# First group of a trunk kernel: write-backs begun by ScalarE at first use, sample parts last in an FFN column pair

**Profile.** The page is one execution under the profiler, slowest core; times in us unless marked ns, Lnnn a source line. Parts: engine busy times, 40 slices in busy tenths (PEclk is TensorE's granted clock), DMA queues, the critical chain, the costliest instruction groups (busy, mean ns, idle before and its releaser), DMA issues.

```text
span 4480.7 us, 73361 instructions; the slowest of 8 cores (4464.3 to 4480.7 us)
## 1 busy us (share of the span) xinstructions
PE 4172.3 (93%) x22842; PEld 2006.3 (45%) x22842; DVE 2717.3 (61%) x3609; ACT 1848.9 (41%) x3377; POOL 968.7 (22%) x1246
## 2 busy tenths in 40 slices
PE   6899897799889999989999999989999999999998
PEld 3454443444444444444444444444444444444444
DVE  2647574636666656665656747665656647666657
ACT  3225354324444335442445326442445326342444
POOL 0002330101421005310242004210142005310053
PEclk9999998899999999999999999999999999999999
DMA  8468453358454322213234122212234222212221
GB/s 158 118 146 177 91 129 71 85 132 181 99 129 128 90 96 90 73 47 98 99 106 142 55 104 90 74 38 81 98 106 131 69 95 87 81 42 76 101 88 62
DMA packets 114529, 443.92 MB, mean 99 GB/s; under 512 B 21386, under 2 KB 31154, under 8 KB 91058
## 3 DMA queue, kind: packets, MB, share of 16 engines
q0 software_dynamic: 65552, 295.98, 25.7%
q1 hardware_dynamic: 48610, 143.25, 9.6%
HBM read 429.55 MB, written 95.62 MB: 117 GB/s over the span
## 4 chain that ended last, share of the span: by engine, by line
PE 74%; DVE 10%; issue 7%; DMA 4%; ACT 3%; SPq 1%; DVEq 0%; POOL 0%; ACTq 0%; POOLq 0%
PE ps L646 48%; PE ps L816 12%; PE ps L670 8%; PE ps L799 2%; DVE tw L1487 1%; DVE x_tok L1190 1%; PE ps L692 1%; DVE tb L1256 1%; DMA wr<-wpk 1%; DVE x_tok L1467 1%; DMA ar<-wdk 1%; DVE tw L1303 1%; DVE gvst L1289 1%; PE ps L619 1%; ACT tb L966 1%
## 5 line engine op out<-in xcount | busy, mean ns | idle before, releaser
L646 PE MATMUL ps<-xT,wr 128*128 128x512 bf16 (+1 forms) x12816 | 2652.2, 364 | 99.1 <-ACT xT L933 36.2
L646 PEld LDWEIGHTS ps<-xT,wr 128*128 128x128 bf16 x12816 | 1200.1, 99 | 1455.3 <-issue 162.4
L1066 ACT ACTIVATE tw<-ps,prm 128x1024 f32<-128x1024 f32 (+1 forms) x448 | 457.9, 1023 | 655.4 <-PE ps L646 655.4
L816 PE MATMUL ps<-ar 128*128 128x512 bf16 x2904 | 646.1, 383 | 21.8 <-ACT stg L1023 17.1
L1487 DVE SCALAR_TENSOR_TENSOR tw<-ps,prm,tw 128x1023 f32<-128x1023 f32 (+1 forms) x448 | 471.4, 1052 | 302.4 <-ACT fcl L1082 137.3
L1036 ACT ACTIVATE tb<-ps,prm 128x1024 bf16<-128x1024 f32 (+1 forms) x200 | 216.0, 1080 | 707.3 <-PE ps L646 707.2
L1596 POOL TENSOR_TENSOR ar<-tw 128x1024 bf16<-128x1024 f32 (+1 forms) x224 | 423.6, 1893 | 374.6 <-ACT tw L1097 200.6
L1489 DVE SCALAR_TENSOR_TENSOR tw<-ps,prm,tw 128x1022 f32<-128x1022 f32 (+1 forms) x448 | 471.8, 1053 | 48.9 <-DVE tw L1487 2.7
L816 PEld LDWEIGHTS ps<-ar 128*128 128x128 bf16 x2904 | 284.6, 99 | 363.1 <-issue 37.2
L1553 POOL DMA_DIRECT2D wr<-wscr x198 | 110.2, 557 | 1527.6 <-PE ps L670 712.0
L1428 DVE TENSOR_TENSOR tw<-ps,tb 128x1024 f32<-128x1024 f32 (+1 forms) x136 | 158.0, 1162 | 372.8 <-PE ps L670 372.5
(11 more groups left out here) (165 smaller groups left out, 3216.5 us busy)
## 6 DMA issues: line engine op xcount, KB each, us to landing
wr<-wscr POOLq DMA_DIRECT2D x108, 1024.0 KB, 5.3
wr<-wscr POOLq DMA_DIRECT2D x72, 768.0 KB, 4.8
wr<-wpk POOLq DMA_DIRECT2D x36, 1024.0 KB, 10.7
wscr<-wr SPq DMA_DIRECT2D x36, 1024.0 KB, 5.8
wr<-wpk POOLq DMA_DIRECT2D x24, 768.0 KB, 8.3
wscr<-wr SPq DMA_DIRECT2D x24, 768.0 KB, 3.3
ar<-wdscr POOLq DMA_DIRECT2D x12, 1536.0 KB, 8.3
x_tok<-xp SPq DMA_DIRECT2D x32, 512.0 KB, 4.9
```

The costliest lines, as they stand in the source:

```text
L646: r = e.matmul(ps[:, b + h // 512, 0:m], lhsT=W[:, kc, c0:c0 + 128], rhs=self.xT[:, kc, t0 + h:t0 + h + m], start=(kc == 0), stop=(kc == 7))
L816: r = e.matmul(ps[:, b + ch, :], lhsT=self.ar[:, 11 + jl, t * 128:(t + 1) * 128], rhs=self.ar[:, jl, ch * 512:(ch + 1) * 512], start=(jl = ...
L1066: e.activation(c, P, AF.Identity, bias=self.p_fcb(l, col), scale=self.p_fcw(l, 2, col)).then_inc(*sg("act_up").up(s))
```

**Timings so far.**

- median of 3 runs: 4487.41 us (4487.07 to 4550.16)
- the profiled execution: 4482.26 us, span 4480.7 us
- PE / DVE / ACT / POOL busy: 93% / 61% / 41% / 22% of the span
- spans of the 8 cores: 4464.3 to 4480.7 us

**Computes.**

```python
for l in range(2):
    h = x @ w_in[l]             # q, k, v | gu, gv | sb, sc, sh
    attn = window_attention(q, k, v)
    gm   = gu * (tril(W_s) @ LN(gv) + b_s)
    scv  = sb * dwconv3(sc * sh)
    mix  = sum_i(sigmoid(x @ w_gate + b_gate)_i * (branch_i @ p_i)) @ w_o
    x = LayerNorm(ALPHA * x + mix)
    a, g = split(dwconv3(x @ w_up, past) + b)      # 2 x 2816 columns
    x = LayerNorm(ALPHA * x + (silu(g) * a) @ w_down)
```

**Change tried.** In the first group the write-back of a piece becomes a step of its own (`wback`), put right behind the first step that uses the piece, and ScalarE begins it instead of SyncE. The write-back of w_down (`wdb`) becomes a step behind the second tile of the down projection, also on ScalarE. The second of the two state steps of the down projection (`fsts`) moves behind its fourth token tile. At the start the first piece is loaded ahead of the sample tile's, and the second piece and the two tables wait until the fourth token tile has landed. The next layer's q waits for the write-back that reads its buffer. In the FFN (the middle columns of each half) a pair is worked as a-AB, g-AB, a-S, g-S, where it was a-AB, a-S, g-AB, g-S; groups 1 to 3 have no S and keep their order. A semaphore of the sample's tables gets a name of its own (`stab`).

```diff
--- before.py
+++ after.py
@@ -409,13 +409,13 @@
             if g == 0 and n % 2 == 0:
                 o += [("sffn", g, l, 6 * hf + n // 2)]
                 o += [("sffl", g, l, 6 * hf + n // 2 + 2)] if 6 * hf + n // 2 + 2 < 12 else []
-            for p in P:
-                o += col(j, "a", p)
+            o += col(j, "a", "AB")
             o, states = o + states, []
             for jj, p in late:
                 o += self.glu(g, l, jj, p)
-            for p in P:
-                o += col(j, "g", p)
+            o += col(j, "g", "AB")
+            for p in P[1:]:
+                o += col(j, "a", p) + col(j, "g", p)
             late = [(j, p) for p in P]
             if hf == 0:
                 o += [("xadd", g, l, 0, t) for t in ([n - 2] if n < 8 else T[6:])]
@@ -437,10 +437,12 @@
         o, T = [], self.tiles(g)
         o += [("dn", g, l, hf, 0, 0)] + late + [("dn", g, l, hf, 1, 0)]
         if g == 0:
-            o += [("fsts", g, l, 6 * hf + 4), ("fsts", g, l, 6 * hf + 5)]
+            o += [("fsts", g, l, 6 * hf + 4), ("wdb", g, l, hf)]
         prev = None
         for t in T:
             o += [("dn", g, l, hf, t, 1 if t < 2 else 2)]
+            if g == 0 and t == 3:
+                o += [("fsts", g, l, 6 * hf + 5)]
             if hf == 1:
                 o += [("lst", g, l, 1, t)]
                 if prev is not None:
@@ -538,11 +540,17 @@
             ends.setdefault(s, []).append(p)
         self.pieces = [(g, l, p) for g in range(NG) for l in range(L) for p in range(33)]
         self.pos = {p: n for n, p in enumerate(self.pieces)}
-        out = []
+        out, used = [], set()
         for s in o:
             out.append(s)
+            for p in self.piece_of(s):
+                if s[1] == 0 and (s[2], p) not in used:
+                    used.add((s[2], p))
+                    out.append(("wback", self.pos[(0, s[2], p)]))
+            if s == ("x16", 0, 3):
+                out += [("wload", 0)]
             if s == ("x16", 0, 8):
-                out += [("wload", n) for n in range(NSLOT)]
+                out += [("wload", n) for n in range(1, NSLOT)]
                 out += [("gprep", 0, 0), ("gprep_s", 0, 0)]
             for p in sorted(ends.get(s, [])):
                 if self.pos[p] + NSLOT < len(self.pieces):
@@ -910,6 +918,18 @@
             k = s[0]
             if k == "init":
                 self.table(e, LN_EXP)
+            elif k == "wback":
+                g, l, p = self.pieces[s[1]]
+                slot, nel = s[1] % NSLOT, piece_el(p)
+                e.wait_ge(*dm("wr%d" % slot).at((g, l, p)))
+                e.dma_start(out=self.scr[l, p, :, 0:nel], in_=self.wr[slot][:, 0:nel]).then_inc(*dm("wb%d" % slot).up((g, l, p)))
+            elif k == "wdb":
+                _, g, l, hf = s
+                s = ("wd", g, l, hf)
+                e.wait_ge(*dm("wd").at(s))
+                for u0, u1 in ((0, 6), (6, 11)):
+                    e.dma_start(out=self.scr_wd[l, hf, :, u0 * 1024:u1 * 1024].rearrange("p (u c) -> p u c", c=1024),
+                                in_=self.ar[:, u0:u1, 0:1024]).then_inc(*dm("wdb").up(s))
             elif k == "tabE":
                 s = ("init",)
                 for i in range(2):
@@ -919,7 +939,7 @@
                 e.activation(self.esink[:], self.esink[:], AF.Exp).then_inc(*sg("act_E").up("sink"))
             elif k == "sck":
                 for i in range(2):
-                    e.wait_ge(*dm("tab%d" % i).at(s))
+                    e.wait_ge(*dm("stab%d" % i).at(s))
                     self.table(e, LN_EXP)
                     e.activation(self.Es[i], self.tw(4 + i), AF.Exp).then_inc(*sg("act_E").up(s + (i,)))
                 for q8 in range(2):
@@ -937,6 +957,8 @@
                 t0, n = SPAN[pt]
                 e.wait_ge(*sg("pe_fm").at(s))
                 src = self.pss(self.bank[s], n)
+                if (nm, c, pt) == ("q", 0, "A") and (g, l) in ((0, 1), (1, 0)):
+                    e.wait_ge(*dm("wdb").at(("wd", 0, 0 if l else 1, 1)))
                 if nm == "sc":
                     if c >= 2:
                         e.wait_ge(*sg("dve_u").at(("fm", g, l, "sh", c - 2, pt)))
@@ -1540,6 +1562,8 @@
                     u = self.last_use[self.pieces[n - NSLOT]]
                     e.wait_ge(*sg("pe_" + u[0]).at(u))
                 if g == 0:
+                    if n == 1:
+                        e.wait_ge(*dm("x16_3").at(("x16", 0, 3)))
                     if n >= NSLOT:
                         e.wait_ge(*dm("wb%d" % slot).at(self.pieces[n - NSLOT]))
                     nel = piece_el(p)
@@ -1625,22 +1649,9 @@
                 e.dma_start(out=self.esink[:].rearrange("p l h -> p (l h)"),
                             in_=self.sinks.rearrange("l h -> (l h)").partition_broadcast(128)).then_inc(*dm("sink").up(s))
                 e.dma_start(out=self.maskt[:], in_=self.masks.rearrange("m s t -> s m t")).then_inc(*dm("mask").up("mask"))
+                e.wait_ge(*dm("x16_3").at(("x16", 0, 3)))
                 for i in range(2):
                     e.dma_start(out=self.tw(i), in_=self.tabs[i]).then_inc(*dm("tab%d" % i).up(s))
-            elif k == "wload":
-                n = s[1]
-                g, l, p = self.pieces[n]
-                if g == 0:
-                    slot = n % NSLOT
-                    nel = piece_el(p)
-                    e.wait_ge(*dm("wr%d" % slot).at(self.pieces[n]))
-                    e.dma_start(out=self.scr[l, p, :, 0:nel], in_=self.wr[slot][:, 0:nel]).then_inc(*dm("wb%d" % slot).up(self.pieces[n]))
-            elif k == "wd" and s[1] == 0:
-                _, g, l, hf = s
-                e.wait_ge(*dm("wd").at(s))
-                for u0, u1 in ((0, 6), (6, 11)):
-                    e.dma_start(out=self.scr_wd[l, hf, :, u0 * 1024:u1 * 1024].rearrange("p (u c) -> p u c", c=1024),
-                                in_=self.ar[:, u0:u1, 0:1024]).then_inc(*dm("wdb").up(s))
             elif k == "xload":
                 _, g, t = s
                 if g > 0:
@@ -1729,7 +1740,7 @@
                 if l > 0:
                     e.wait_ge(*sg("pool_glu").at(("prod", g, l - 1, 21, "S")))
                 for i in range(2):
-                    e.dma_start(out=self.tw(4 + i), in_=self.tabs[2 + i]).then_inc(*dm("tab%d" % i).up(("sck", g, l)))
+                    e.dma_start(out=self.tw(4 + i), in_=self.tabs[2 + i]).then_inc(*dm("stab%d" % i).up(("sck", g, l)))
                 s = ("ucin_s",) + s[1:]
                 for w in self.ld_free(s, 0):
                     e.wait_ge(*w)
```

**Outcome.** New time over old: 1.0069, so slower.

The changed kernel takes 4528.33 us (median of 12 runs, lowest 4515.29) against 4496.12 us (median of 12, lowest 4481.66) of the kernel before: ratio 1.0069, 95% interval 1.0040 to 1.0098. It is slower by about 31 us (0.69%; the interval is 18 to 44 us), where 79 us less had been forecast. The profiled execution took 4518.13 us, its span is 4516.6 us.

What follows compares the result with a forecast made beforehand. TensorE, busy in 93% of the span, was taken as the bound, with only its idle time in the first group to be won. The terms 52 + 8 + 5 + 14 = 79 us gave 4408 us, range 4378 to 4445.

Steps and rivals of the forecast that it cites:

- 5 us of gain: First group's FFN: sample's two parts last of a column pair leave VectorE's work unchanged; 5 of 31.2 us waits won.
- Small transfers held behind SyncE's write-backs: First group: SyncE's in-order write-backs delay small transfers, 63.4 us of TensorE waits; write-backs on ScalarE's queue win 52 us.
- these two terms: First group: 52 us from small transfers no longer held up, and 14 us of slow matmuls given back by shorter stalls.
- The gating weights' share: First group: TensorE's 8.5 us wait on the gating weights, counted among the 63.4 us behind SyncE's write-backs.
- Start-up: Kernel start: tables and later pieces no longer compete with the first token tiles (23.3 us of waiting); 8 us won.
- The clock: Clock row 0.8 from 672 to 896 us, behind the longest wait; shorter stalls give back about 14 us.
- The forecast's other side: First group: ScalarE's issues and later write-backs delay evictions and loads, rings stay full; no gain, near 4490 us; within 2% 0.63.

**Why the prediction was wrong.**

**The main cause: the new order of the FFN's column pairs.** In the first group a pair was worked as wide a, sample a, wide g, sample g, and the change made it wide a, wide g, sample a, sample g. The prediction said that this leaves VectorE's work as it is and counted 5 us of gain from it. That step failed: it weighed the engines' loads and left out how soon a bank is wanted again and what VectorE's small operations meet. With the old order put back alone, the rest of the change took 0.9875 of the time before (interval 0.9793 to 0.9958); with the new order alone in the kernel before, the ratio was 1.0156 (1.0071 to 1.0240), a cost of some 70 us. In the changed kernel the four up projections take 515 us, with the old order put back 419 us: 96 us for the order, against 5 us of gain in the forecast. Two causes account for most of the 96 us.

*First, how soon a PSUM bank is wanted again.* TensorE may start a part only when VectorE has taken the last tap from the part that was in its bank. Wide parts need an even pair of banks, and a sample part fills the odd bank that such a step leaves over. Followed through the kernel's own assignment, in the middle columns a wide part of the old order came at least four takes behind the a-sample part in its bank, with the wide g part of the same pair in between (some 4 us of matmuls). In the new order twelve wide parts in each layer come three takes behind. For six of them only the g-sample part and a small transpose lie between, 1 us or less, and for the other six the next pair's wide a as well. And VectorE must first do both taps of the wide g part, which now stands ahead of the a-sample part. The changed kernel's timeline (start, us, engine, line, operation):

```profile
453.60 0.33 DVE L1518 SCALAR_TENSOR_TENSOR cs<-ps,prm,cs 128x112 f32<-128x112 f32 x1
453.61 4.51 PE L654 MATMUL ps<-xT,wr 128*128 128x512 bf16 x32 [2.24 <-DVE cs L1522]
...
461.64 0.33 DVE L1518 SCALAR_TENSOR_TENSOR cs<-ps,prm,cs 128x112 f32<-128x112 f32 x1
461.88 1.51 DVE L1520 SCALAR_TENSOR_TENSOR cs<-kT,prm,cs 128x16 f32<-128x16 f32 x1
463.31 0.31 DVE L1522 SCALAR_TENSOR_TENSOR cs<-ps,prm,cs 128x96 f32<-128x96 f32 x1
...
463.98 6.27 PE L654 MATMUL ps<-xT,wr 128*128 128x512 bf16 x16 [5.50 <-DVE cs L1522]
```

TensorE stands 5.50 us until L1522 of the a-sample part is done (L1522 is VectorE's last operation that reads a sample part's bank), and L1522 stands behind two wide taps. Over the four up projections this wait is 90.8 us, before it was 34.4. With the banks taken from the pair used longest ago, and nothing else changed, it fell to 1.8 us and the second halves from 117 to 101 us, where the old order has 99. That choice of banks brings waits of its own, some 42 us in either order, so its worth is read from the difference between the two orders: 96 us over the four up projections with the kernel's own choice, 41 us with the banks so chosen (467 and 426 us). The bank distance is 55 us of the 96, 12 to 14 us in each stage.

*Second, VectorE in the first halves.* There it is busy 94 of 110 us in the kernel before, so nothing may be added. The new order adds: the sample's small operations that read SBUF alone (L1520 on 16 columns, L1525 on 32), 0.24 us at the shortest, stand until an operation of GpSimd has ended, and more of them now fall into one. In the changed kernel:

```profile
454.52 2.04 DVE L1525 SCALAR_TENSOR_TENSOR cs<-kT,prm,cs 128x32 f32<-128x32 f32 x1 [0.17 <-DVE cs L1522]
```

```profile
454.17 2.35 POOL L1620 TENSOR_TENSOR ar<-tw 128x1024 bf16<-128x1024 f32 x1 [1.20 <-ACT tw L1119]
```

GpSimd's product ends at 456.52 us, VectorE's operation on 32 columns at 456.56. In the up projections of layer 0, before and after, 43 of these small operations took over 0.4 us, and 38 of them ended within 0.12 us of an operation of GpSimd that had started earlier. The Trainium skill, "SBUF — State Buffer", section "SBUF: two separate sides", calls the port pair that the two engines share "an **exclusive lock**, not a bandwidth split", taken by a VectorE operation with two SBUF inputs against one of GpSimd that reads SBUF. By that rule, the trace agrees: L1520 and L1525 read `kT` and `cs`, both in SBUF, and their means are 853 and 797 ns, while L1518 and L1522, with one input in PSUM, keep 0.30 to 0.33 us. In sum the two small operations took 21.1 us in layer 0's first half before and 29.8 us after. With GpSimd's wide work cut to 8 of 1024 columns, and the banks taken from the pair used longest ago, the two orders differed by 3 us in each first half, where the difference had been 19 and 15 us with its full work. On these banks and with GpSimd's full work the small operations take 28.1 us in the new order and 20.0 in the old, and 8.1 us do not make 19 by themselves. The delay is passed on: ScalarE, which needs the last of these operations before it can go on, waited 16.4 us for it in the new order and 4.1 in the old, and 3.1 in both with GpSimd's wide work cut. Behind the waits the granted clock fell to 0.88, where the old order on the same banks has 0.94, and 7 us of the difference are TensorE's busy time (103.44 and 96.12 us). How the rest of the 19 us splits was not separated.

In the second halves it went the other way: the two small operations fell from 16.6 to 11.2 us in layer 0, and the stage still grew from 104 to 117 us. There the bank distance costs the time, and the small operations do not. Of the order's 96 us, 11 us are left with both the other choice of banks and GpSimd's cut (428 and 417 us), and their cause is open.

**Small transfers held behind SyncE's write-backs, 63.4 us of waits, of which 52 us were to come back.** The mechanism is right and the size nearly. In the changed kernel SyncE's queue no longer stands behind weights, where it stood 127.3 us behind the w_down loads, and ScalarE's 48.2 us on the staging tile around the end of layer 0 are gone. With the old order put back, the four down projections fall from 229 to 181 us and the up projections from 440 to 419 us, 69 us in all, the clock's part included and the start-up not; the forecast for these two terms was 52 + 14 = 66 us. The whole time falls by about 56 us, with an interval of 19 to 93. The gating weights' share (8.5 us) did not come: that wait is the same 8.5 us before, after and with either part of the change alone, so it did not come from the write-backs.

**Start-up, forecast 8 us.** The key and value projection begins at 63 us instead of 67: 4 us. The wait on the first token tiles fell from 23.3 to 14.6 us, while that on the parameters ahead of them rose from 14.1 to 19.4.

**The clock, 14 us to be given back.** It was given back where stalls went away: the second down projection of layer 0 takes 46 us instead of 68, stall included, and the granted clock in it is 1.00 instead of 0.85. Before, then after (window, its length, busy us of each engine, granted clock, DMA share, GB/s):

```profile
653.00:721.00 68.00, 47.47 (x247) 22.77 (x246) 35.11 (x58) 24.18 (x55) 5.41 (x11) 0.85 0.29 65
688.00:734.00 46.00, 46.00 (x253) 22.54 (x252) 35.48 (x59) 24.29 (x55) 5.52 (x11) 1.00 0.43 123
```

But the new waits took it again in the first halves of the up projections (0.98 to 0.88 in the first).

**The forecast's other side** named late write-backs and ScalarE's issues, and an end near 4490 us. It came true in a small part only. GpSimd's loads waited 130.3 us for write-backs, and TensorE waited 8.7 us for weights (5.5 and 3.2) where it was 1.9 before; both of these waits lie between the layers and are most of the 8 us lost there. The up projections with the write-backs alone are as short as before or shorter. That the time ended near and above 4490 us has another cause, the order.

**What to carry to other kernels.**

A change of order in a pipeline through PSUM has to be counted in the distance between a bank's release and its next use, which the engines' loads do not show: list for every take how many takes lie behind the last user of its bank, and what the releasing engine must do first. Where the engine that frees the banks is nearly full, as VectorE was here with 94 of 110 us, see also which of its operations meet GpSimd's in time. When a change has two independent parts, time each alone; here one gained about 56 us and the other lost about 70. And when a cure is tried, try it on the old order too: taking the bank used longest ago won 48 us of 515 in the new order and lost 7 of 419 in the old one, and only the pair showed that it took away 55 us of the order's 96.

**What the runs showed of the hardware.**

A VectorE operation on 16 or 32 columns with two inputs in SBUF took between 0.24 and 2.15 us, 38 of the 43 long ones in layer 0 ending together with an operation of GpSimd, and a mere change of order moved the sum of such operations in one stage from 21.1 to 29.8 us and in another from 16.6 to 11.2. VectorE's wide taps, with one input in PSUM, stayed at 1.28 us in the same stages. The granted clock of a stage was lower where TensorE stood more: 0.98 with 15 us of 110 idle, 0.88 with 34 of 142 idle, 0.85 with 21 of 68 idle, 0.95 again with 18 of 115 idle.
